# Local attention: both key blocks' scores merged before the exponential, GpSimd masking the own keys' weights

### What does this kernel compute?

```python
WINDOW = BLOCK = 128
scores = einsum('bnqhgd,bnkhd->bnhgqk', qb, kb) * scale      # kb: previous block, own block
diff = (BLOCK + arange(BLOCK))[:, None] - arange(2 * BLOCK)[None, :]
mask = ((diff >= 0) & (diff < WINDOW))[None] & kvalid[:, None, :]
scores = where(mask, scores, -inf)
probs = softmax(concatenate([scores, sink], -1), -1)[..., :-1]
o = einsum('bnhgqk,bnkhd->bnqhgd', probs, vb)
y_sw = (o * silu(sw_z)) @ w_branch_swa
```

### Which lines change?

The mask leaves one key of each pair (k of the previous block, k of the own block) to a query. VectorE now copies the own block's scores over the previous block's where they are valid (a predicated copy within PSUM), puts the sink logit beside them, and takes one maximum; ScalarE makes one exponential of 129 columns for each head, whose running sum holds the sink. So 128 weights are left per query where 256 were: half the transposes, and half the high and low splits. The output is V_previous times all weights plus (V_own - V_previous) times the weights masked to own keys; the masked weights, both high and low parts, are one multiplication of 128x1024 on GpSimd, and TensorE waits for it between the two halves of the values. TensorE's mask products go, but for a short padding one for the first query block. The turns run over the query blocks of half of the heads first, and the final norm's gain is loaded later.

```diff
+def turn_of(w):
+
+    return w % 8 // 2, 2 * (w // 8) + w % 2
+
...
+        vd = sb("vd", [P, NT, 2, P], F32R, at[0] - 4 * KB)
...
+        def four_heads(tile, w):
+
+            return tile[:, 2 * (w % 2):2 * (w % 2) + 2, :, :].rearrange("p i e k -> p (i e) k")
+
+        def four_scores(w):
+
+            return ps[:, 2 * (w % 2):2 * (w % 2) + 2, :].rearrange("p i (e k) -> p (i e) k", e=2)
...
-        mask_sb, mask_sw, mask_sw0 = consts_r[:, 384:512], consts_r[:, 384:640], consts_r[:, 640:784]
+        mask_sb, own_keys, mask_pad = consts_r[:, 384:512], consts_r[:, 512:640], consts_r[:, 640:752]
+        own_to_query = tri.bitcast(I32)
...
+                    pool.tensor_tensor(v_step[:, 1:, :], tokw[:, 1:, 1152:1280], tokw[:, 0:3, 1152:1280], ALU.subtract)\
+                        .then_inc(v_step_ready, 1)
+                    pool.tensor_tensor(v_step[:, 0, :], tokw[:, 0, 1152:1280], v_meta[:], ALU.subtract)\
+                        .then_inc(v_step_ready, 1)
...
+            def window_own_parts(w):
+
+                pool.wait_ge(tw_lo, 10 + w + 1)
+                both = lambda own: pwt[:, :, own, :].rearrange("p s (h n) -> p s h n", n=P)
+                pool.tensor_tensor(both(1), both(0).bitcast(F32), insert_dim(insert_dim(own_keys.bitcast(F32), 1, 4), 1, 2),
+                                   ALU.mult).then_inc(window_own, 1)
+
             for w in range(16):
 
-                nk = P + (META if w < 4 else P)
+                p4 = four_heads(pw, w)[:, :, 0:P]
+                at_ = 128 + 4 * (w % 2)
                 pool.wait_ge(inv_ready, w + 1)
-                for i in (2 * w, 2 * w + 1):
-                    at_ = 128 + 4 * (i % 4)
-                    pool.tensor_tensor(pw[:, i % 4, :, 0:nk], pw[:, i % 4, :, 0:nk],
-                                       insert_dim(small2[:, at_:at_ + 2], 2, nk), ALU.mult).then_inc(pw_ready, 1)
+                pool.tensor_tensor(p4, p4, insert_dim(small2[:, at_:at_ + 4], 2, P), ALU.mult).then_inc(pw_ready, 1)
+                if w:
+                    window_own_parts(w - 1)
                 if w >= 2:
                     window_gated(w - 2)
                 if w >= 3:
@@ -682,6 +723,7 @@
                     part_low(19, GATE_SLAB_LOW.index(w), 4, gate_slab_hi)
                 if w in BRANCH_LOW:
                     part_low(20, BRANCH_LOW.index(w), 2, branch_hi)
+            window_own_parts(15)
...
             def transposed_hi(w):
-                for kb in range(2):
-                    act.wait_ge(tw_done, 10 + 2 * w + kb + 1)
-                    if w and kb == 0:
-                        act.wait_ge(swo_done, w)
-                    copy(pwt[:, 0, kb, :], ps[:, 4 + kb, :]).then_inc(tw_hi, 1)
+                act.wait_ge(tw_done, 10 + w + 1)
+                if w:
+                    act.wait_ge(swo_done, w)
+                copy(pwt[:, 0, 0, :], ps[:, 4 + w % 2, :]).then_inc(tw_hi, 1)
 
             def window_exp(w):
-                nk = P + (META if w < 4 else P)
-                by_i = lambda at_: small2[:, at_ + 8 * (w % 2):at_ + 8 * (w % 2) + 8].rearrange("p (i a) -> p i a", i=2)
-                act.wait_ge(bias_ready, 2 * w + 2)
+                act.wait_ge(bias_ready, w + 1)
                 if w >= 2:
-                    act.wait_ge(tw_done, 10 + 2 * (w - 2) + 2)
-                act.activation(by_i(64)[:, :, 2:4], by_i(96)[:, :, 0:2], ACT.Exp)
-                for i in (2 * w, 2 * w + 1):
-                    m = 4 * (i % 4)
-                    for e in range(2):
-                        last = act.activation(pw[:, i % 4, e, 0:nk], ps[:, i % 4, 256 * e:256 * e + nk], ACT.Exp,
-                                              bias=small2[:, 32 + m + e:32 + m + e + 1],
-                                              accum_out=small2[:, 64 + m + e:64 + m + e + 1])
-                    last.then_inc(sw_exp, 1)
+                    act.wait_ge(tw_done, 10 + (w - 2) + 1)
+                for c in range(4):
+                    m = 4 * (w % 2) + c
+                    last = act.activation(four_heads(pw, w)[:, c, 0:P + 1], four_scores(w)[:, c, 0:P + 1], ACT.Exp,
+                                          bias=small2[:, 32 + m:33 + m], accum_out=small2[:, 64 + m:65 + m])
+                    if c % 2:
+                        last.then_inc(sw_exp, 1)
 
...
+            def value_steps_low():
+
+                dve.wait_ge(vw_hi, 2)
+                for g in range(2):
+                    last = low(vd[:, :, g, 64:128], v_step[:, :, 64 * g:64 * g + 64], vd[:, :, g, 0:64], 0.5)
+                last.then_inc(vw_lo, 1)
...
             def transposed_lo(w):
 
-                for kb in range(2):
-                    dve.wait_ge(tw_hi, 10 + 2 * w + kb + 1)
-                    low(pwt[:, 1, kb, :], ps[:, 4 + kb, :], pwt[:, 0, kb, :]).then_inc(tw_lo, 1)
+                dve.wait_ge(tw_hi, 10 + w + 1)
+                low(pwt[:, 1, 0, :], ps[:, 4 + w % 2, :], pwt[:, 0, 0, :]).then_inc(tw_lo, 1)
...
             def window_max(w):
 
-                nk = P + (META if w < 4 else P)
-                for i in (2 * w, 2 * w + 1):
-                    mi = 32 + 4 * (i % 4)
-                    dve.wait_ge(sw_scored, i + 1)
-                    dve.reduce_max(small2[:, mi:mi + 2], ps[:, i % 4, :].rearrange("p (e k) -> p e k", e=2)[:, :, 0:nk],
-                                   AX.X, negate=True).then_inc(max_done, 1)
-
-            def window_bias(w):
-
-                m, hp = 8 * (w % 2), 4 * (w % 4)
-                by_i = lambda at_: small2[:, at_ + m:at_ + m + 8].rearrange("p (i a) -> p i a", i=2)[:, :, 0:2]
-                heads = lambda ap: ap.rearrange("p (i a) -> p i a", i=2)
-                dve.wait_ge(max_done, 2 * w + 2)
-                link(dve.tensor_tensor(by_i(32), by_i(32), heads(small2[:, 160 + hp:164 + hp]), ALU.min))
-                dve.tensor_tensor(by_i(96), by_i(32), heads(sink[:, hp:hp + 4]), ALU.add).then_inc(bias_ready, 2)
+                u, m, z = turn_of(w)[1], 4 * (w % 2), four_scores(w)
+                dve.wait_ge(sw_scored, 2 * w + 2)
+                link(dve.copy_predicated(z[:, :, 0:P], insert_dim(own_to_query, 1, 4), z[:, :, P:]))
+                link(dve.tensor_copy(z[:, :, P:P + 1], insert_dim(sink[:, 4 * u:4 * u + 4], 2, 1)))
+                dve.reduce_max(small2[:, 32 + m:36 + m], z[:, :, 0:P + 1], AX.X, negate=True).then_inc(bias_ready, 1)
 
             def window_norm(w):
 
-                m = 8 * (w % 2)
-                sums = small2[:, 64 + m:72 + m].rearrange("p (i a) -> p i a", i=2)
-                inv = small2[:, 128 + m:136 + m].rearrange("p (i a) -> p i a", i=2)[:, :, 0:2]
+                m = 4 * (w % 2)
                 dve.wait_ge(sw_exp, 2 * w + 2)
-                link(dve.tensor_tensor(inv, sums[:, :, 0:2], sums[:, :, 2:4], ALU.add))
-                dve.reciprocal(inv, inv).then_inc(inv_ready, 1)
+                dve.reciprocal(small2[:, 128 + m:132 + m], small2[:, 64 + m:68 + m]).then_inc(inv_ready, 1)
 
...
             def window_scores(w):
 
-                n, u = w // 4, w % 4
-                at_key, nk = (0, META + P) if n == 0 else (META + P * (n - 1), 2 * P)
+                n, u = turn_of(w)
+                at_key, nk = (META + P * (n - 1), 2 * P) if n else (0, META + P)
+                frm = 2 * P - nk
                 if n == 0:
-                    pe.wait_ge(tw_lo, 4 + 2 * w)
+                    pe.wait_ge(tw_lo, 4 + 2 * u)
                 for i in (2 * w, 2 * w + 1):
                     if i >= 4:
                         pe.wait_ge(sw_exp, i - 3)
-                    b = ps[:, i % 4, :].rearrange("p (e k) -> p e k", e=2)[:, :, 0:nk]
-                    pe.matmul(b, lhsT=ident_r, rhs=insert_dim(mask_sw if n else mask_sw0, 1, 2), start=True, stop=False,
-                              skip_group_check=True)
+                    b = ps[:, i % 4, :].rearrange("p (e k) -> p e k", e=2)
+                    if n == 0:
+                        pe.matmul(b[:, :, 0:frm], lhsT=ident_r, rhs=insert_dim(mask_pad, 1, 2), start=True, stop=True,
+                                  skip_group_check=True)
                     for e in range(2):
-                        q = qw[:, 2 * (i % 8) + e, P * n:P * n + P]
+                        q = qw[:, 4 * u + 2 * (i % 2) + e, P * n:P * n + P]
                         for part in range(2):
-                            m = pe.matmul(b[:, e, :], lhsT=q, rhs=kw[:, part, u // 2, at_key:at_key + nk],
-                                          start=False, stop=part == 1, skip_group_check=True)
+                            m = pe.matmul(b[:, e, frm:], lhsT=q, rhs=kw[:, part, u // 2, at_key:at_key + nk],
+                                          start=part == 0, stop=part == 1, skip_group_check=True)
                     m.then_inc(sw_scored, 1)
 
             def window_transposed(w):
-                for kb in range(2):
-                    frm = 0 if kb == 0 else (META if w < 4 else P)
-                    if w:
```

(121 more changed lines are left out.)

### What did one profiled run look like?

How to read it: one execution, slowest core, us unless ns; L and a number is a source line. 1 busy time by engine, 2 the same in 40 slices (tenths; PEclk the granted TensorE clock), 3 DMA queues, 4 the chain that set the end, 5 groups by cost and what they waited for, 6 DMA issues and landing times.

```text
span 972.1 us, 13078 instructions
## 1 busy us (share of the span) xinstructions
PE 956.1 (98%) x4854; PEld 805.9 (83%) x4854; DVE 641.6 (66%) x951; ACT 493.0 (51%) x911; POOL 259.1 (27%) x205
## 2 busy tenths in 40 slices
PE   7999999999999999999999999999999999999997
PEld 6988888888888888888888888888888887888886
DVE  5677777937787687846656798699557985312314
ACT  5445665724435655625447777423557982221212
POOL 2216200003226200002352010340325885224131
PEclk9999999999999999999999999999999999999999
DMA  9332201133422301133323011132320113233312
GB/s 299 101 122 69 88 23 44 50 124 91 142 87 87 104 27 44 44 130 83 109 91 96 31 44 44 44 96 83 117 74 1 44 44 94 80 93 102 129 44 87
DMA packets 64991, 80.39 MB, mean 83 GB/s; under 512 B 5520, under 2 KB 48656, under 8 KB 64928
## 3 DMA queue, kind: packets, MB, share of 16 engines
q1 hardware_dynamic: 63024, 76.64, 24.8%
q10 hardware_dynamic: 1904, 2.88, 0.9%
HBM read 77.42 MB, written 2.10 MB: 82 GB/s over the span
## 4 chain that ended last, share of the span: by engine, by line
PE 53%; issue 30%; DVE 6%; ACT 5%; POOL 3%; DMA 1%; POOLq 0%; ACTq 0%; DVEq 0%
PE ps L1956 14%; PE ps L1958 14%; PE ps L1957 14%; PE ps L2013 1%; PE ps L2015 1%; PE ps L2014 1%; PE ps L2477 1%; PE ps L2492 1%; DVE wlo L1609 1%; DVE sp L1703 1%; ACT spr L967 1%; POOL small L562 1%; POOL small L575 1%; DMA x<-in_x 1%; PE ps L2505 1%
## 5 line engine op out<-in xcount | busy, mean ns | idle before, releaser
L607 POOL TENSOR_TENSOR wlo<-raw,whi 128x2048 fp32r<-128x2048 f32 (+1 forms) x22 | 97.0, 4410 | 183.6 <-ACT whi L961 174.2
L1956 PE MATMUL ps<-whi,hhi 128*128 128x512 f32 (+1 forms) x320 | 115.7, 362 | 1.0 <-ACT sp L1059 0.3
L1958 PE MATMUL ps<-whi,hlo 128*128 128x512 f32 (+1 forms) x320 | 114.5, 358 | 0.0
L1957 PE MATMUL ps<-wlo,hhi 128*128 128x512 f32 (+1 forms) x320 | 114.5, 358 | 0.0
L1956 PE MATMUL ps<-hhi,whi 128*128 128x512 f32 x288 | 113.4, 394 | 0.0
L1958 PE MATMUL ps<-hhi,wlo 128*128 128x512 f32 x288 | 112.3, 390 | 0.0
L1957 PE MATMUL ps<-hlo,whi 128*128 128x512 f32 x288 | 112.2, 390 | 0.0
L961 ACT ACTIVATE whi<-raw 128x2048 fp32r<-128x2048 f32 (+1 forms) x29 | 53.0, 1826 | 82.5 <-PE ps L1958 74.1
L1280 DVE TENSOR_TENSOR wlo<-raw,whi 128x2048 fp32r<-128x2048 f32 (+1 forms) x29 | 63.6, 2193 | 37.5 <-ACT whi L728 30.9
L728 ACT ACTIVATE whi<-raw 128x2048 fp32r<-128x2048 f32 (+1 forms) x29 | 52.1, 1796 | 69.4 <-PE ps L1958 69.4
L2013 PE MATMUL ps<-hhi,whi 128*128 128x512 f32 x192 | 76.8, 400 | 0.0
(11 more groups left out here) (329 smaller groups left out, 2323.2 us busy)
## 6 DMA issues: line engine op xcount, KB each, us to landing
raw<-in_w_in SPq DMA_DIRECT2D x42, 1024.0 KB, 5.3
raw<-in_w_out SPq DMA_DIRECT2D x12, 1024.0 KB, 5.0
raw<-in_w_in SPq DMA_DIRECT2D x10, 512.0 KB, 3.9
raw<-in_w_branch_swa SPq DMA_DIRECT2D x4, 1024.0 KB, 5.0
raw<-in_w_branch_sb SPq DMA_DIRECT2D x4, 512.0 KB, 3.5
x<-in_x ACTq DMA_DIRECT2D x3, 512.0 KB, 6.8
out<-x SPq DMA_DIRECT2D x3, 512.0 KB, 2.6
ws<-in_spatial_w SPq DMA_DIRECT2D x2, 512.0 KB, 6.9
```

What stands on the lines that cost most here:

```text
L607: pool.tensor_tensor(wlo[s][:, 0:n, :], raw[s][:, 0:n, :], whi[s][:, 0:n, :].bitcast(F32), ALU.subtract).then_inc(slab_split, 1)
L1956: pe.matmul(out_ap, lhsT=lhi(k), rhs=rhi(k), start=first and k == 0, stop=False, skip_group_check=True)
L1957: pe.matmul(out_ap, lhsT=lhi(k), rhs=rlo(k), start=False, stop=False, skip_group_check=True)
L1958: m = pe.matmul(out_ap, lhsT=llo(k), rhs=rhi(k), start=False, stop=last and k == n - 1, skip_group_check=True)
```

### How long did it take before?

| | |
|---|---|
| median of 3 runs | 974.29 us (974.1 to 974.49) |
| profiled execution | 973.93 us, span 972.1 us |
| TensorE (PE) busy | 956.1 us, 98% |
| PE weight loads | 805.9 us, 83% |
| VectorE (DVE) | 641.6 us, 66% |
| ScalarE (ACT) | 493.0 us, 51% |
| GpSimd (POOL) | 259.1 us, 27% |
| granted TensorE clock | 0.998 |

### What happened to the run time?

The kernel now needs 1.8% more time.

The kernel after the change takes 991.85 us (median of 4 runs, 991.58 to 993.47) against 974.39 us; the ratio is 1.0184, 95% interval 1.0169 to 1.0199. It is slower by 17.5 us, and above the range that was given.

The account below looks back on a forecast made before the run. The prediction took the window stage to wait for GpSimd, in a 5.4 us loop against TensorE's 4.2. Mean turns of about 5.7 us add 9 us in 15 turns, some 4 come back: 979.0 us, range 967.0 to 987.0.

Parts of the forecast that it names:

- Three terms of its sum: Prediction's sum: nothing ahead of the window stage, 9 us added in 15 turns, some 4 us taken back.
- an earlier branch product: Tail behind the window stage: branch product starts without the last turns; with a weight part fitting into waiting, some 4 us.
- 9 us for the turns: Window stage: a mean turn of about 5.7 us is 0.6 over the kernel before, 9 us in 15 turns.
- TensorE's relief: Window stage: fewer transposes save 0.4 us a turn, mask products 0.55; 14 us in 15 turns, less about 1 for padding.
- The loop: Window stage, chain through GpSimd's masking and other engines: 2.4 + 2.3 + 0.7 = 5.4 us a turn against TensorE's 4.2.
- GpSimd's turn with a weight split: Window stage: GpSimd's own work needs 6.2 us in the six turns that also split a weight part, 4.9 otherwise.
- The 4 us taken back: Window stage and tail: a weight part fits into waiting, branch product starts without the last turns; some 4 us back.
- The other side: Window stage: masking costs only the scaling's 1.6 ns an element, loop falls below 5 us, time 966 us; chance of faster 0.28.

### Why was the prediction right in direction and wrong in size?

**The main cause.** The window stage waits for GpSimd's masking, the multiplication of the 128x1024 transposed weights by the own keys' mask, which TensorE needs before the second half of the values. It takes 2.36 us, in a chain in which masking, second half of the values, ScalarE's copy of one half of the output, VectorE's addition of the halves and VectorE's low split of the next weights each wait for the one before. That chain takes 5.65 us a turn, and 5.95 where GpSimd's own work fills the turn, against 5.1 us a turn of the kernel before. With the masking cut to a quarter of the queries from the second turn on, all else in place, the kernel took 967.99 us, 0.9941 of the time of the kernel before (interval 0.9924 to 0.9957), where the whole change took 1.0184. That is 2.4% of the time, about 24 us, for 1.6 us of masking in 15 turns. In the profiles 23.0 us of the difference lie in the stage; another 1.8 us lie ahead of it, where the two kernels are the same and TensorE's clock differed.

**What failed.** The prediction of 979.0 us put 4.7 us on the kernel before, and 17.5 were measured. Three terms of its sum failed. It put nothing for the steps ahead of the stage, where 4.9 us were lost. It took some 4 us back for waiting that a weight part fills and for an earlier branch product, the output product behind the stage, and nothing came back; 0.9 us more were lost behind the stage. And it put 9 us for the turns, where the stage lost 12.3.

**TensorE's relief: right.** The prediction said that fewer transposes and no mask products free about 1 us a turn of TensorE, some 13 us in all. With the masking cut to a quarter the stage ran 80.9 us from its first scores to the start of its last value product, against 91.6 before: the relief is real, some 11 us, and the masking hides it.

**The loop: right, and a little too short.** The prediction put the masking at 2.3 us from GpSimd's subtractions, and it took 2.36. The Trainium skill, GPSIMD Engine Reference, section 3.1, gives about 2.6 cycles for each element of a two-input operation on this engine at 1.2 GHz, by which 1024 would take an estimated 2.2 us; the trace comes near it, with 2.36 us. The loop was put at 5.4 us and measured 5.65: 2.36 for the masking, 0.73 for the second half of the values, 2.42 from its end to the end of the low split, and 0.14 between them. GpSimd's turn with a weight split was put at 6.2 and measured 5.95.

By the transposes' starts, from which the prediction read its 5.1 us, the 15 turns grew from 77.5 to 87.0 us, by 9.5 where 9 was forecast. What the 9 us left out are the ends of the stage: 0.5 us more ahead of the first transposes, and 2.3 us more from the last transposes to the last value product, where TensorE waits 1.7 us for one more masking. From masking to masking the last turn took 7.6 us, with VectorE splitting a weight slab beside GpSimd's gating; with the masking cut to a quarter it took 5.9, still 1.6 us more than a middle turn, so the masking isn't all of it. The first took 6.4 us, but TensorE didn't wait for the masking there: 15 of the 16 maskings were waited for.

**The 4 us taken back: wrong.** The prediction let a weight part fit into waiting, and the branch product start without the last turns. What follows the stage's last value product took 165.3 us instead of 164.4; these 0.9 us were not taken apart. In TensorE's order the branch product stands behind the last values, and in the kernel before it already followed them without a wait (807.45 and 807.91 us), so a looser condition for its start gives nothing. And a weight part fitted only in part: the turns that carry one took 5.95 us against 5.65, with GpSimd never idle.

**What was left out: the stage starts 4.9 us late.** The sum held nothing for the steps that the change adds ahead of the stage, the value differences on GpSimd and their parts on ScalarE and VectorE. VectorE's last output of the other attention came at 671.0 us instead of 667.3, and TensorE waited 2.5 us for it. Then eight products ran 0.2 us slower each at half clock (0.43 us apart instead of 0.23), 1.6 us, and 0.6 us of offset were there already at 592 us. With the differences made later, the wait fell to 1.7 us and the time was 990.25 us; this alone lies within the uncertainty. In that profile the stage started 2.5 us earlier, but 1.6 of it is the half clock, which was absent there. On top of the masking cut to a quarter the same edit took 967.99 to 966.29 us, with no overlap of the runs. So the steps ahead of the stage are shown to cost 1.7 us there, not the whole 4.9. By the traces the low parts of the differences are 0.7 us of VectorE's 3.7, and a value split that ran beside GpSimd's subtraction, in 1.16 us instead of 0.41, is 0.75; the rest was not taken apart. The early offset comes and goes between executions: the last product ahead of the wait started at 667.70 us before, at 668.27 after, and in three of the edited kernels from 667.41 to 667.98.

**The other side.** The prediction named 966 us for a loop that falls below 5 us, if the masking cost only the 1.6 ns an element of the scaling. That price was too low: in the kernel before the scaling took 1.04 us for 512 elements, 2.0 ns each, by which 1024 take an estimated 2.1 us and the loop 5.2. The masking took 2.36 us, 2.3 ns an element. The time for a short loop was about right: with a masking of 0.74 us it was 967.99 us.

**One instruction.** With the masking in two instructions, the high parts before VectorE's low split is done, the kernel took 985.17 us, about 7 us below the change. Turns without a weight split fell from 5.65 to 4.82 us, those with one rose from 5.95 to 6.08. So part of the loss comes from waiting for both parts, and after that GpSimd's work is the limit.

### What carries over to other kernels?

Before moving work from a full engine to an idle one, follow the chain from that work back to itself through all the engines, and compare its length with the turn of the full engine; a low share of busy time over the whole span says nothing of that. Add up the receiving engine's work for the longest turn, not the mean one. Count also the preparation that a rewrite needs, ahead of the stage, on engines that stand just before a wait of the full one.

### What did the runs show that was not expected?

**The clock after a wait.** After a wait of 2.5 us at 671 us TensorE's products were 0.43 us apart for about 3.4 us in the profile of the change, the lower of its two clock levels (1.2 GHz, and 2.4 otherwise), which cost 1.6 us. The slow products began 1.0 us after the wait. With the masking in two instructions, after a wait of the same length at the same place, they began with the first one; with the masking cut to a quarter the profile shows 0.23 us throughout. In the stage, the waits of up to 2.0 us in each turn left the clock at 1.00 in the profile of the change. That is not so in every profile: with the masking in two instructions a wait of 1.97 us before 761.90 us was followed by slower products, and the granted clock was 0.91 from 751 to 771 us and from 791 to 811; with the value differences made later it was 0.91 from 791 to 811 us. These two lines, of the change, are the early stretch and one in the middle of the stage, from busy times by stretch (us, TensorE busy and its instructions, the same for its weight loads, VectorE, ScalarE, GpSimd, then granted clock, DMA share, GB/s):

```profile
668.00:684.00 16.00, 13.50 (x54) 10.68 (x54) 14.02 (x23) 4.35 (x5) 0.00 (x0) 0.89 0.27 74
...
751.00:771.00 20.00, 14.90 (x83) 11.72 (x82) 10.36 (x25) 11.73 (x41) 19.09 (x16) 1.00 0.01 1
```

The Trainium skill, TensorE: Matmul & The Clock Gate, section "What's actually happening", says that the clock gate passes half or all of the pulses by TensorE's recent activity, and that the moment of a change varies from run to run; the traces agree, with 0.43 against 0.23 us for the two levels, and after equal waits, with slow products from the first on, from 1.0 us on, or none.

**VectorE and GpSimd hold each other up.** These rows of the timeline after show it, first ahead of the stage, then in the last turn:

```profile
628.95 4.93 POOL L633 TENSOR_TENSOR wlo<-raw,whi 128x2048 fp32r<-128x2048 f32 x1 [6.17 <-ACT whi L1003]
...
629.88 4.09 DVE L1651 SCALAR_TENSOR_TENSOR vwm<-v_meta,vwm 32x64 fp32r<-32x64 f32 x1 [0.46 <-ACT vw L1009]
...
635.15 0.40 DVE L1651 SCALAR_TENSOR_TENSOR vwm<-v_meta,vwm 32x64 fp32r<-32x64 f32 x1
...
815.37 3.75 DVE L1650 TENSOR_TENSOR wlo<-raw,whi 128x2048 fp32r<-128x2048 f32 x1 [0.84 <-ACT whi L1003]
...
816.92 2.78 POOL L683 TENSOR_TENSOR yw<-yw,gate_sw 128x256 f32<-128x256 f32 x1
```

An instruction of VectorE on 32x64 values took 4.09 us and ended with GpSimd's split, where its twin took 0.40 us. In the last turn VectorE's split took 3.75 us, where the same size took 2.29 at 666.21 us, and GpSimd's masking ran until 816.96; then GpSimd's gating took 2.78 us instead of 0.73, until VectorE's split had ended. The Trainium skill, SBUF — State Buffer, section "SBUF: two separate sides", calls the pair of ports that the two engines share an exclusive lock, held for its whole instruction by the one that starts first; on VectorE's side an instruction with two inputs from SBUF takes part in it, against one of GpSimd that reads SBUF. These rows agree: the long instructions of both engines end only after the other's has.
